# Order of ScalarE and VectorE work where a feed-forward layer turns to block products, in a two-stack transformer kernel

### What does this kernel compute?

```python
for layer in range(DEPTH):                      # first stack
    ...
    h = rms_norm(x, ffn_norm[layer])
    gate, up = jnp.split(h @ w_gate_up[layer], 2, axis=-1)
    x = x + (jax.nn.silu(gate) * up) @ w_down[layer]
...
for layer in range(DEPTH):                      # second stack
    ...
    h = rmsnorm(x, g_ffn_pre[layer])
    y = swiglu(h, w_ffn_gu[layer], w_ffn_down[layer])
    x = x + rmsnorm(y, g_ffn_post[layer])
```

### Which lines change?

It alters three things. (1) In `residual_out` (layers 0 and 1) ScalarE makes all four `gain_part` and the first two `combined_high`, and VectorE makes `combine(0)`, `combine(1)` and `combined_low(0)`; the rest of the feature sums in `gate_up` stands in another order, with `combined_low(3)` and two weight sums inside the wait for the root. (2) The gate tiles of the classic blocks are evicted to PSUM banks 6 and 7 (`gate_bank`), not to `tmpa`; silu, product, high and low parts of them work there. (3) All classic steps are taken out of `gate_up`: in the first pair's body ScalarE copies after q0 and takes one high part, then does both Silus, the next high part, the copies after q2 and q3, and only then the first `classic_high`. VectorE does the first product after two weight sums, ahead of its first addition of a copy, and the first `classic_low` ahead of the addition that q6 waits for. Two waits of VectorE on its own results come with it.

```diff
@@ gate_up, ScalarE
-                if name not in TOGETHER:
-                    high(c0 + LEAD)
-                combined_high(0)
-                gain_part(2, gname)
-                combined_high(1)
-                gain_part(3, gname)
                 if name in TOGETHER:
+                    combined_high(0)
+                    gain_part(2, gname)
+                    combined_high(1)
+                    gain_part(3, gname)
                     combined_high(2)
                     root_rows()
                     high(c0 + LEAD + 1)
+                    high(c0 + LEAD + 2)
+                    combined_high(3)
                 else:
+                    high(c0 + LEAD)
+                    combined_high(2)
+                    combined_high(3)
                     root()
                     high(c0 + LEAD + 1)
-                    combined_high(2)
-                high(c0 + LEAD + 2)
-                combined_high(3)
+                    high(c0 + LEAD + 2)
                 high(c0 + LEAD + 3)
-                classic_silu(f, 0)
-                classic_high(0)
@@ pairs, ScalarE
                     elif part == "a":
-                        classic_silu(f, CLASSIC - 1)
+                        for j in range(CLASSIC):
+                            classic_silu(f, j)
                     ahead(1)
                     copy_part(pair, i, 1, 2, "a")
                     copy_part(pair, i, 2, 3, "c")
+                    if pair == 0 and part == "a":
+                        classic_high(0)
@@ residual_out, ScalarE
                     publish(m, gname)
-                gain_part(0, gname)
-                gain_part(1, gname)
+                    if m >= 6:
+                        combined_high(m - 6)
+                    if m >= 4:
+                        gain_part(m - 4, gname)
@@ gate_up, VectorE
-                    scaled((tmpa if m % 2 else tmpb)[:, m // 2], ps[:, (g0 + m) % 4, :]).then_inc(evac_done, 1)
+                    dst = gate_bank(m // 2) if m % 2 else tmpb[:, m // 2]
+                    scaled(dst, ps[:, (g0 + m) % 4, :]).then_inc(evac_done, 1)
...
                 if f < 2:
+                    combine(2, gname)
+                    combined_low(1)
+                    two_sums()
+                    combine(3, gname)
+                    combined_low(2)
+                    inverse_rms(rstd, 1e-5, meanwhile=last_low_and_sums)
+                    evict(0)
+                    evict(1)
+                    low_of_sum(first, 0, 2)
...
                 evict(2)
                 low_of_sum(first, 0, 5)
-                classic_product(0)
-                classic_low(0)
                 evict(3)
@@ pairs, VectorE
                     ahead(3)
                     ahead(4)
+                    if pair == 0 and part == "a":
+                        classic_product(0)
                     done(1)
                     copied(0)
...
                     ahead(2)
+                    if pair == 0 and part == "a":
+                        dve.wait_ge(prod_ready, f * FJ + 1)
                     added("b")
...
                     ahead(5)
+                    if pair == 0 and part == "a":
+                        classic_low(0)
+                        dve.wait_ge(hl_ready, f * FJ + 1)
                     done(4)
@@ residual_out, VectorE
                     if m:
                         publish(m - 1, gname)
+                    if m in (5, 6):
+                        combine(m - 5, gname)
+                    if m == 6:
+                        combined_low(0)
```

### What does the profiler show before the change?

One profiled execution on the slowest core, in us unless ns is written; L12 is line 12 of the kernel. 1 busy time (PEld: TensorE's weight loads), 2 busy tenths in 40 slices (PEclk: granted clock), 3 DMA queues, 4 the chain that ended last, 5 costly groups with the idle time before them and its releaser, 6 DMA issues.

```text
span 2733.9 us, 47224 instructions
## 1 busy us (share of the span) xinstructions
PE 2649.6 (97%) x16306; PEld 2319.8 (85%) x16306; DVE 1678.8 (61%) x2881; ACT 1337.1 (49%) x2426; POOL 1451.9 (53%) x953
## 2 busy tenths in 40 slices
PE   9999999999999999999999998999999999999997
PEld 7777899898877889898878787998987888799996
DVE  6774858477454948555555229584757653685674
ACT  7665535356564535353265335453547443453543
POOL 4654456564454556565445535665654463465653
PEclk9999999999999999999999999999999999999998
DMA  4301132333302223232213311322322341132322
GB/s 177 121 2 47 70 108 93 108 117 108 102 25 73 78 93 116 88 134 83 99 47 123 116 57 54 114 93 93 124 96 90 108 154 41 53 116 85 123 78 93
DMA packets 69276, 252.78 MB, mean 92 GB/s; under 512 B 7680, under 2 KB 7936, under 8 KB 68864
## 3 DMA queue, kind: packets, MB, share of 16 engines
q1 hardware_dynamic: 68112, 247.43, 26.5%
q10 hardware_dynamic: 1008, 3.28, 0.4%
HBM read 248.58 MB, written 2.10 MB: 92 GB/s over the span
## 4 chain that ended last, share of the span: by engine, by line
PE 84%; DVE 9%; ACT 4%; issue 2%; DMA 0%; POOL 0%; DVEq 0%; SPq 0%; POOLq 0%; ACTq 0%
PE ps L747 14%; PE ps L749 14%; PE ps L748 14%; PE ps L1140 10%; PE ps L1142 10%; PE ps L1144 10%; PE ps L914 3%; PE ps L952 2%; PE ps L937 2%; PE ps L856 1%; DVE xl L1976 1%; PE ps L858 1%; PE ps L857 1%; ACT pr L1446 1%; DVE x L2517 1%
## 5 line engine op out<-in xcount | busy, mean ns | idle before, releaser
L628 POOL TENSOR_TENSOR w_lo<-w_raw,w_hi 128x1024 fp32r<-128x1024 f32 x300 | 725.8, 2425 | 709.9 <-ACT w_hi L1377 681.6
L1377 ACT ACTIVATE w_hi<-w_raw 128x1024 fp32r<-128x1024 f32 x302 | 316.7, 1055 | 298.1 <-PE ps L749 236.5
L674 POOL TENSOR_TENSOR w_lo<-w_raw,w_hi 128x512 fp32r<-128x512 f32 x240 | 353.0, 1485 | 131.6 <-ACT w_hi L1361 127.4
L747 PE MATMUL ps<-xh,w_hi 128*128 128x512 f32 x980 | 388.1, 396 | 11.1 <-POOL w_lo L628 3.7
L1140 PE MATMUL ps<-t_hi,w_hi 128*128 128x256 f32 x1280 | 366.2, 286 | 25.3 <-issue 25.3
L749 PE MATMUL ps<-xh,w_lo 128*128 128x512 f32 x980 | 382.7, 391 | 0.0
L748 PE MATMUL ps<-xl,w_hi 128*128 128x512 f32 x980 | 382.7, 390 | 0.0
L1142 PE MATMUL ps<-t_lo,w_hi 128*128 128x256 f32 x1280 | 365.6, 286 | 0.0
L1144 PE MATMUL ps<-t_hi,w_lo 128*128 128x256 f32 x1280 | 365.3, 285 | 0.0
L674 POOL TENSOR_TENSOR w_lo<-w_sum,w_hi 128x512 fp32r<-128x512 f32 x160 | 208.9, 1325 | 256.9 <-ACT w_hi L1361 256.9
L747 PE MATMUL ps<-hh,w_hi 128*128 128x512 f32 x704 | 274.5, 390 | 0.0
(11 more groups left out here) (342 smaller groups left out, 5685.5 us busy)
## 6 DMA issues: line engine op xcount, KB each, us to landing
w_raw<-weights_in SPq DMA_DIRECT2D x462, 512.0 KB, 3.3
x<-x_in SPq DMA_DIRECT2D x4, 512.0 KB, 7.8
mem<-mem_in ACTq DMA_DIRECT2D x2, 1024.0 KB, 4.7
x_out<-x SPq DMA_DIRECT2D x4, 512.0 KB, 2.6
rope<-rope_in SPq DMA_DIRECT2D x1, 512.0 KB, 10.6
tab<-tables_in ACTq DMA_DIRECT2D x2, 256.0 KB, 2.7
tab<-tables_in SPq DMA_DIRECT2D x1, 384.0 KB, 11.1
small<-small_in ACTq DMA_DIRECT2D x1, 326.5 KB, 5.2
```

The lines of the kernel that those rows point to most:

```text
L628: nc.gpsimd.tensor_tensor(w_lo[:, slot], w_raw[:, slot], w_hi.bitcast(f32)[:, slot], ALU.subtract).then_inc(lo_ready, 1)
L674: last = nc.gpsimd.tensor_tensor(quad(w_lo, name, q), src, quad(w_hi, name, q).bitcast(f32), ALU.subtract)
L747: nc.tensor.matmul(dst, w_hi[:, slot, w], hi, start=first, stop=False)
L1377: A(w_hi[:, s], w_raw[:, s], ACT.Copy).then_inc(hi_ready, 1)
```

### What were the times without the change?

| what | value |
|---|---|
| median of 3 runs | 2737.75 us (2736.84 to 2740.32) |
| the profiled execution | 2736.07 us |
| its span (first to last instruction) | 2733.9 us |
| TensorE busy | 2649.6 us, 97% |
| VectorE, ScalarE, GpSimd busy | 1678.8, 1337.1, 1451.9 us |
| mean granted TensorE clock | 0.989 of full speed |

### What happened to the run time?

The kernel now needs 0.66% less time.

The changed kernel takes 2719.56 us (median of 6 runs, 2717.47 to 2723.8), the kernel before, run beside it, 2737.36 (6 runs, 2735.65 to 2742.94). The ratio is 0.9934, 95% interval 0.9924 to 0.9943: 0.66% or 17.8 us faster, where 21.2 less than the profiled execution was forecast. The 2719.56 us lie inside the stated range of 2711.5 to 2724, and 0.6 above the forecast's own of 2712 to 2719. The profiled execution of the changed kernel is its slowest, 2723.8 us with a span of 2721.5.

What follows compares the result with a forecast made beforehand. TensorE, busy 97%, bounds the kernel, so only its gaps and low-clock stretches can give time back: 15.0 us in layers 0 and 1 plus 6.2 in 2 and 3, 21.2 in all, gives about 2716 us, range 2711.5 to 2724.

Steps and rivals of the forecast that it cites:

- the forecast's own: Range of 2712 to 2719 us, from 2.3 to 4.5 gained per layer in 2 and 3 and 0 to 0.4 lost in the loop.
- In layer 2 it is the same: Claim that layer 2's copy is late as in layer 0: it ends at 1683.54, although the `t_lo` were done at 1680.19.
- 7.5 each forecast: Layers 0 and 1: q2 follows q1 without a gap and q6 starts 7.8 us earlier, less 0.3; 15.0 for two.
- The term for the residual loop: Layers 0 and 1: last `xl` 0.8 to 1.5 us later behind GpSimd, 0 to 0.4 lost per layer, 0.3 taken.
- The steps behind: Layers 0 and 1: `evict(0)` in time by 1.6 us, copy after q2 by 0.1, q6's addition by 0.5.
- 3.1 each forecast: Layers 2 and 3: TensorE goes on 3.3 us earlier, q6 starts at 1688.4 against 1691.5; 6.2 for two.
- the clock's term: Layers 2 and 3: clock assumed to fall again behind the gap, q2 and q3 taking 5.03 us, q6 wanted at 1688.25.
- One bound: Layers 2 and 3, nothing held: only the clock decides, q6 wanted at 1687.0 at full speed, a gain of 4.5 us.
- rival 2: Layers 2 and 3: VectorE lets go earlier, nothing held, clock kept, 2 x 1.4 us more, no loop loss; 2712.5; chance 0.07.
- rival 1: Wait moves to q4 or q6, costing 1.5 us per layer in 0 and 1, 1 in 2 and 3; 2721; chance 0.23.
- rival 3: Layers 0 and 1: Silu's table load costs a pause hidden before, 1.3 us in each layer; 2719 us; chance 0.02.
- rival 5: Pair loop: VectorE becomes the bound, TensorE waits at line 2253 in all 80; at 0.4 us per pair 2748; chance 0.04.

### Why was the prediction right?

**What bounds q2.** Right in that the copy, behind the classic steps on ScalarE, held q2. In layers 0 and 1 ScalarE's wait there was for VectorE's product, 2.32 us, and clearing VectorE's backlog removed the whole gap. "In layer 2 it is the same" was too short: there ScalarE waited only 0.76 us for the product, and the rest of the 3.35 us by which q2 moved is work of its own that stood ahead of the copy, the table load most of all. In the kernel before:

```profile
1679.44 1.28 ACT L1538 ACT_TABLE_LOAD   x1
...
1682.12 0.63 ACT L1542 ACTIVATE hh<-tmpb 128x512 fp32r<-128x512 f32 x1 [0.76 <-DVE tmpb L2195]
```

The backlog keeps the other 3.82 us of that gap: with the copy out of its way q2 comes 2.3 us earlier, and TensorE then waits for VectorE's low parts instead. The two kinds of layers divide as the two halves of the change do: feature sums moved alone give all of layers 0 and 1, classic steps moved alone give all of 2 and 3. What I had not said is that in layers 0 and 1 the order on ScalarE, by itself, is worth nothing once the backlog is gone (10.19 with the old order, 10.26 with the new).

**Layers 0 and 1: 7.5 each forecast, 7.97 and 7.25 measured.** The term for the residual loop, 0.3, was 0. The last `xl` is done 4.3 us behind gate_up's first matmul (284.52), 0.75 later than before where 0.8 to 1.5 was forecast, and 0.45 before it is needed; TensorE waits for none in either layer. VectorE's timeline shows the delay by GpSimd falling after it, on a `combine`:

```profile
288.09 0.74 DVE L1955 SCALAR_TENSOR_TENSOR xl<-x,small,xh 128x512 fp32r<-128x512 f32 x1
...
289.14 2.60 DVE L2110 SCALAR_TENSOR_TENSOR t_f<-x,small,x_f 128x256 f32<-128x256 f32 x1
```

GpSimd's operation runs from 289.07 for 2.39, to 291.46, and the one of VectorE that reads two SBUF tensors ends 0.28 behind it. The rest of the difference is that the layers before weren't alike: 18.23 and 17.51 us, by how long the clock stayed low behind the gap. I had taken layer 0 for both. From q2's start to q4's it is 5.14 us there and 4.41 in layer 1; the forecast's 5.03 ends where q3's last matmul starts. That the two layers and the residual loop add up to 15.2, as against 15.0, is in part luck: the 0.6 taken off for the loop in both layers wasn't lost, and layer 1 gave 0.7 less than layer 0. The steps behind were close: `evict(0)` ends at 304.89, 2.3 us before q0 (1.6 forecast), the copy after q2 is 0.12 late (0.1 to spare forecast), q6 is on time.

**Layers 2 and 3: 3.1 each forecast, 2.98 and 2.17 measured.** q2 moved by 3.35 (3.3 forecast), with 3.82 of gap left (3.9). The line that q6 waits for ended 8.19 us behind the restart (8.05 forecast), and the two weight sums took 2.8 (2.9). But the clock recovered earlier than I assumed: q2 and q3 took 4.43 us, not 5.03, so that q6 was wanted at 14.15 from q0 and started at 15.20, held by VectorE. In the forecast VectorE decided too, by only 0.15 us (1688.4 against 1688.25), so the error in the clock's term didn't reach the sum. Of the 0.9 missing in layer 3, 0.8 is before's: it took 18.89 there, not 19.67.

One bound was summed wrong: at full speed q6 would be wanted at 1680.35 + 48 x 0.119 = 1686.1, not 1687.0, so with nothing held VectorE's 1686.6 would decide and the gain would be 4.9, not 4.5. The forecast itself doesn't use it; the lower end of its own range and rival 2 do, by 0.4 a layer.

**The sum.** 20.4 us at the four first pairs against 21.2; layers 2 and 3 gave 5.2 and not 6.2. The medians show 17.8, the two profiles 12.4. What lies between is elsewhere, where the forecast had nothing change, and a part of it is where the clock happens to fall. Two executions of one kernel (`rstd` on ScalarE, its two runs), the stretch from 1405 to 1425 us:

```profile
1405.00:1425.00 20.00, 18.60 (x85) 15.28 (x84) 9.48 (x21) 11.67 (x24) 6.61 (x3) 1.00 0.23 82
```

```profile
1405.00:1425.00 20.00, 18.54 (x78) 15.10 (x77) 9.49 (x21) 11.66 (x24) 5.69 (x3) 0.91 0.22 78
```

One has 85 matmuls there and the other 78. From layer 1 to layer 2 the executions with this low stretch take 1.6 to 1.8 us longer. Both profiles of the changed kernel have it, neither of before. Over all profiles, elsewhere took 2562.8 to 2572.2 us; the kernel before had 2564.2 and 2564.0, the changed one 2572.2 and 2570.4, the one with the feature sums alone 2562.8, the one with the early copy 2563.9. The start, which no edit touches, makes much of that: the 401st matmul comes between 93.6 and 98.7 us.

Behind that matmul a pattern is left. Against the first profile before, the second loses 0.3 us, the two other kernels that keep the classic steps in their old place gain 1.0 and 1.3, and the eight profiles with the steps moved lose 0.2 to 3.5. So the classic steps' new place may cost something elsewhere, of the size of the 2.6 us between first pairs and medians. It isn't fixed: the kernel with the early copy has every part of the change and loses 0.2, and the two runs with `rstd` on ScalarE lose 1.0 and 2.5. No experiment tells why, so it stays open.

**The rivals.** The wait did move (rival 1), to q6 in layers 2 and 3. My forecast had q6 wait for VectorE by 0.15 us there, and it was 0.9, because q4 and q5 were through earlier; q6 itself came 0.2 later than forecast, 15.20 us behind q0 against 14.96. Where only the copy moves, rival 1 is the whole story, and at q4. The Silu's table causes no pause (rival 3): the load ends at 311.02 and Silu starts at 311.04, and the load itself starts 0.02 behind ScalarE's previous operation, as in the kernel before. The Trainium skill, page "ScalarE: Activation LUTs", section "What ACT_TABLE_LOAD costs", counts a drain of about 1380 ns on top of the load; neither trace shows one. VectorE kept pace in the loop (rival 5): no wait at line 2270 but the two, and VectorE idles 0.82 us ahead of it on average, as the view of that line says (us, times):

```profile
L2270 DVE TENSOR_TENSOR ps<-ps,ev x80: 431/433/433, 314.8 to 2667.1; 128x256 f32<-128x256 f32 x80
...
  PE ps L1144: 62.2, 76
```

### What carries over to other kernels?

When a bottleneck engine waits for a cheap copy, look past the copy to what its engine waited for. Here the copy alone bought 0.1%, and clearing the backlog behind it in two of four layers, by doing part of the work in an earlier loop with idle time, bought 0.6%. Then follow a repair into the next period before you count it: q6 came 2.8 us earlier in one experiment and the third pair no earlier at all. And where two engines hold each other, count how long operations are held, not only how long they work: 1.2 us of added work cost 0.17.

### What was not expected of the hardware?

The clock's low stretch is not one size, and here the length of the gap doesn't set it. From q2's start to q4's, 24 matmuls of 128x256, it took 5.1 to 5.2 us behind the gaps of layer 0 (5.5) and layer 2 (7.2), and 4.3 to 4.4 behind the same gaps in layers 1 and 3, in both profiles of the kernel before; at the 2.4 GHz level it takes 2.9. Behind the gaps of 3.8 us in the changed kernel it took 4.4 in both layers, and behind gaps of 3.1 (`rstd` on ScalarE) 3.8 to 4.5. Behind the early copy's several short waits, 4.1 us in all, the clock fell twice. So a shorter gap can give back more than its own length, or not: in layer 2 q2 moved by 3.35 us and q4 by 4.1 (15.36 to 11.29 from q0), in layer 3 both moved by 3.3.
